# Moving the modulation-row loads ahead of other transfers in one DMA-issuing loop of a two-layer diffusion kernel

**Profiler page.** How to read it: one execution, slowest core, us unless ns; L and a number is a source line. 1 busy time by engine, 2 the same in 40 slices (tenths; PEclk the granted TensorE clock), 3 DMA queues, 4 the chain that set the end, 5 groups by cost and what they waited for, 6 DMA issues and landing times. The chain is left out here.

```text
span 3790.7 us, 48339 instructions
## 1 busy us (share of the span) xinstructions
PE 3382.2 (89%) x18430; PEld 3136.1 (83%) x18430; DVE 1830.6 (48%) x2323; ACT 1110.1 (29%) x1765; POOL 802.6 (21%) x393
## 2 busy tenths in 40 slices
PE   2688869999999999988898799999999999888889
PEld 1566669798889999976788798888989999867889
DVE  7645533345445474267543232544543762377351
ACT  2344443244434112122111232433432111122111
POOL 3222112112211121121122221121121211112123
PEclk9998989999999999999999899999999999999999
DMA  6444342333221474365443433332223664466434
GB/s 205 147 133 134 123 153 103 98 83 86 82 70 51 169 258 173 133 220 202 149 150 132 154 124 117 86 91 63 78 70 102 239 223 142 160 203 201 155 115 158
DMA packets 210550, 524.37 MB, mean 138 GB/s; under 512 B 36388, under 2 KB 84133, under 8 KB 208966
## 3 DMA queue, kind: packets, MB, share of 16 engines
q1 hardware_dynamic: 201382, 462.72, 36.7%
q10 hardware_dynamic: 8960, 58.73, 4.7%
HBM read 392.69 MB, written 155.73 MB: 145 GB/s over the span
## 5 line engine op out<-in xcount | busy, mean ns | idle before, releaser
L2090 PE MATMUL ps<-hh,w_high 128*128 128x384 f32 x1152 | 415.9, 361 | 5.5 <-ACT attn_fout L2241 4.4
L2090 PE MATMUL ps<-hh,w_low 128*128 128x384 f32 x1152 | 395.9, 344 | 0.0
L2090 PE MATMUL ps<-hl,w_high 128*128 128x384 f32 x1152 | 394.8, 343 | 0.0
L1309 PE MATMUL ps<-hh,w_high 128*128 128x384 f32 x1344 | 310.6, 339 | 7.2 <-PEq L116 7.2
L1309 PE MATMUL ps<-hl,w_high 128*128 128x384 f32 x1344 | 306.5, 335 | 0.0
L1309 PE MATMUL ps<-hh,w_low 128*128 128x384 f32 x1344 | 306.3, 335 | 0.0
L2400 DVE TENSOR_REDUCE attn_nmax<-ps 128x1 f32<-128x1280 f32 x144 | 195.4, 1357 | 152.3 <-PE ps L2113 152.3
L2420 DVE TENSOR_TENSOR attn_wl<-ps,attn_wh 128x512 fp32r<-128x512 f32 (+2 forms) x200 | 117.5, 587 | 290.3 <-ACT attn_wh L2277 290.3
L1309 PEld LDWEIGHTS ps<-hh,w_high 128*128 128x128 f32 x1344 | 240.2, 189 | 11.6 <-POOLq L1415 7.8
L2267 ACT ACTIVATE low<-ps,attn_nmax 128x1280 f32<-128x1280 f32 x144 | 176.6, 1227 | 232.6 <-DVE attn_nmax L2400 232.6
L1309 PEld LDWEIGHTS ps<-hh,w_low 128*128 128x128 f32 x1344 | 240.8, 189 | 0.0
(11 more groups left out here) (291 smaller groups left out, 7583.3 us busy)
## 6 DMA issues: line engine op xcount, KB each, us to landing
tables<-in_dft_conv ACTq DMA_DIRECT2D x64, 512.0 KB, 5.3
gates<-attn_fout SPq DMA_DIRECT2D x144, 192.0 KB, 2.2
branch_gate<-gates SPq DMA_DIRECT2D x48, 576.0 KB, 4.0
w_raw<-in_w_mg ACTq DMA_DIRECT2D x48, 512.0 KB, 4.1
mixin_grow<-in_w_ada SPq DMA_DIRECT2D x48, 512.0 KB, 3.7
conv_dh<-tables SPq DMA_DIRECT2D x96, 256.0 KB, 2.9
conv_dl<-tables SPq DMA_DIRECT2D x96, 256.0 KB, 3.2
aux<-qk SPq DMA_DIRECT2D x64, 288.0 KB, 6.0
```

Of the source, the lines that this page charges most:

```text
L1309: last = pe.matmul(dst, w[:, b, k, :], x[:, k, cols], start=(k == 0 and n == 0), stop=(k == KD - 1 and n == 2))
L2090: last = pe.matmul(ps[:, X_BANK, 0:CH], w[:, j % 2, k, :], x[:, k, (c % 3) * CH:(c % 3 + 1) * CH], start=(k == 0 and n == 0), stop=(k == K ...
```

**Timings so far.**

| | us |
|---|---|
| median of 3 runs | 3782.48 (3782.23 to 3792.22) |
| profiled execution, its own time | 3792.22 |
| its span in the profile | 3790.7 |
| TensorE matmul busy | 3382.2 (89%) |
| VectorE busy | 1830.6 (48%) |
| ScalarE busy | 1110.1 (29%) |
| GpSimd busy | 802.6 (21%) |

**Computes.**

```python
def trunk_layer(x, cond, p, lam, lam_init, rope, ctx_k, ctx_v):
    mod = jax.nn.silu(cond) @ p['w_ada'] + p['b_ada']        # shift, scale, gate
    shift, scale, gate = jnp.split(mod[:, None, :], 3, axis=-1)
    h = rms_norm(x, p['norm_g']) * (1.0 + scale) + shift
    proj = h @ p['w_in']
    hy_u, hy_z, q, k, v, at_z, pl_u, pl_z, mg = jnp.split(proj, cuts, axis=-1)
    y_hy = hyena_branch(hy_u, p) * jax.nn.silu(hy_z)   # starts with a 3-tap convolution of hy_u
    ...
    y_pl = pool_branch(pl_u, p) * jax.nn.silu(pl_z)
    ...
    return x + gate * out, kv
```

**Modification.** In SyncE's loop over the tiles, the loads of `w_ada` blocks 2t and 2t+1, which stood behind the store of the convolved tile t-1, now stand ahead of that store, and at step t the blocks 2t+2 and 2t+3 are loaded. The wait inside `load_ada(i)`, until VectorE has used block i-2, is unchanged.

```diff
                 for t in range(T_END):
                     if 3 <= t + 2 < T_END:
                         load_w(t + 2) if t >= 1 else None
+                    for i in (2 * t + 2, 2 * t + 3):
+                        if i < NA:
+                            load_ada(i)
                     if t == T_Z - 2:
                         load_y(0)
                         load_y(1)
                     if CT <= t - 1 < T_PL:
                         store_conv(t - 1)
-                    for i in (2 * t, 2 * t + 1):
-                        if 2 <= i < NA:
-                            load_ada(i)
```

**Outcome.** Run time went up by 3.1%.

The kernel after takes 3904.51 us (median, 3897.84 to 3906.85); the kernel before, beside it, 3786.87 us (3782.23 to 3792.22). The ratio is 1.0307, with a 95% interval of 1.0285 to 1.0330: 118 us slower. The profiled span is 3907.8 us with a mean granted TensorE clock of 0.945 (before: 3790.7 and 0.958).

A forecast was written before the change was run, and what follows sets the result against it. A once-per-tile cycle through the late weight load was to replace TensorE's 12.48 us pace: 18.7 us, 68 us more in eleven tiles, less 9 given back, 59 a layer, 118 in two; 3898 us, range 3865 to 3940.

The forecast's parts named there:

- the conv stores add nothing: SyncE's conv stores, now also behind the wait for VectorE, were said to lie inside the cycle and add 0 us.
- a cycle closes once per tile: Mixer stage: weight load t+3 leaves one VectorE tile later, so a loop closes every tile, not every two; 6.2 us more each.
- The length of the cycle: VectorE's tile, issue, landing, cast and eviction in the mixer stage, summed to 18.7 us against TensorE's 12.48.
- VectorE 9.9: Cycle term: VectorE's work on one mixer tile, 9.9 us.
- issue 1.5: Cycle term: issue of the modulation load, two stores and the weight load, about 1.5 us.
- landing 5: Cycle term: the weight load's landing, about 5 us, estimated between 3.7 (modulation loads) and 7.0 (weights before).
- cast and eviction 2.2: Cycle term: ScalarE's weight cast and its eviction before VectorE's next tile, 2.2 us.
- Excess: Time the cycle adds over TensorE's pace: 6.2 us in each of eleven tiles (weights 3 to 13), 68 us a layer.
- what TensorE gives back: TensorE, a tile ahead of the eviction, was said to return about 9 us a layer, leaving 59.
- the banks and ScalarE's idle time do not absorb it: Rejects the rival that double-buffered banks and ScalarE's 10.29 us idle per tile keep the span at 3782 us; same: 0.05.

**Why the prediction was right.**

The main cause: SyncE issues its transfers in one order, and the change put a wait for VectorE's current tile ahead of the next weight load. That closed a cycle once per tile: VectorE's tile, weight load, ScalarE's cast and eviction, VectorE's next tile. It is longer than TensorE's tile, 18.6 us on average against 12.48, and cost 118 us. With the deeper modulation loads kept, but the weight load and the conv store issued ahead of them, the kernel took 3781.14 us, the time of the kernel before (ratio 0.9998, 0.9984 to 1.0013). The forecast was 118 us more, and 117.6 were measured; most of the 7 us between 3898 and 3904.51 is that the kernel before took 3786.87 us beside the changed one and 3782.48 when the forecast was made; 118 us on top of that would also have been 3900, not 3898. The step that held least well is that the conv stores add nothing.

- **That a cycle closes once per tile.** The prediction said that the weight load of tile t+3 would leave after VectorE's tile t, when ScalarE already wants it, and that ScalarE's order (cast ahead of eviction) passes the delay back to VectorE. So it was: twelve casts of layer 0 waited for their weights, 180.7 us in all, where before ScalarE had waited for TensorE. With the weight load alone put ahead of the modulation loads, the kernel took 3814.50 us: three quarters of the loss were gone.
- **The length of the cycle.** Forecast 18.7 us: VectorE 9.9, issue 1.5, landing 5, cast and eviction 2.2 (these terms add up to 18.6). One measured turn had 9.83, 1.64, 5.57 and 2.22. The mean over the eleven turns was 18.6 us (1285.32 to 1489.43 in layer 0), but of two kinds: about 17.5 us in the first five, which have no conv store, and 19.5 in the other six. Issue and landing took about 0.7 and 4.5 us in the first five, and 1.6 to 2.3 and 5.3 to 6.5 us in the six with stores. The forecast of 1.5 and 5 lies between the two kinds and describes neither of them, so that the mean came out within 0.1 us is in part luck.
- **Excess and what TensorE gives back.** Forecast 68 us of excess in a layer less 9 given back. Measured: the eleven turns took 204.1 us against 137.2, so 66.9 more, and from the last convolved tile to the table load 6.6 us came back (58.6 us against 65.2). Net 60.3, forecast 59. The excess was forecast 1 us too high and the give-back, for which no working was given, 2 us too high; the two errors cancel in part.
- **That the banks and ScalarE's idle time do not absorb it.** ScalarE's 10.29 us of idle were not spare time for a late load, since VectorE's tile with cast and eviction is 12.1 us by itself, and the load's issue and landing come on top. With one block of modulation rows loaded early in place of two (the weight load leaves after the first modulation of VectorE's tile and not after the second, 2.6 us sooner) the kernel took 3856.93 us, so the loss follows the length of the cycle.
- **That the conv stores add nothing.** This held less exactly than it was put. The wait for a late store is hidden inside the larger cycle: VectorE never waited for one in the changed kernel. But they make its turns longer. Their issue between VectorE's end and the weight load costs 1 us a turn: 19.5 us against 18.4 with the stores put back ahead of the modulation loads (that kernel took 3892.52 us; its ratio of 1.0290 and the 1.0307 of the change have overlapping intervals). The weights' landing is also 1.1 us longer on average in the turns with stores; that the stores' traffic does this was not tested by itself. And the hidden wait is real: with the weight load alone moved out of its way, it cost 30 us by itself, a turn of about 17 us in the last tiles of each layer. The expectation for that kernel had reckoned 13.9 us and a lag that the banks would absorb. VectorE's next start came 5.42 us after the store's issue; such stores landed in 2.7 us before the change and in 4.9 there, and 14.7 of the 28.9 us lost in a layer were absorbed.
- **TensorE's clock.** The prediction left it out. In the kernel after, the granted clock fell within the slowed tiles, as rows of busy time by stretch show (us; stretch, its length, then busy time and count of TensorE matmuls, its weight loads, VectorE, ScalarE and GpSimd; granted clock; DMA share; GB/s). Before:

```profile
1377.00:1401.00 24.00, 24.00 (x141) 24.00 (x140) 18.41 (x21) 4.38 (x8) 4.80 (x2) 1.00 0.73 266
```

After:

```profile
1377.00:1401.00 24.00, 17.52 (x94) 17.20 (x93) 14.07 (x19) 2.19 (x4) 2.34 (x1) 0.86 0.42 142
```

  Inside it, also after:

```profile
1391.00:1393.00 2.00, 0.00 (x0) 0.00 (x0) 1.10 (x1) 0.86 (x3) 2.00 (x1) 0.50 1.03 360
1393.00:1395.00 2.00, 1.80 (x6) 1.81 (x7) 1.97 (x2) 0.00 (x0) 0.14 (x1) 0.50 0.41 164
```

  TensorE stood idle, waiting for the next tile's high and low parts, from about 1386.7 to 1393.2. In that pause the granted clock went from 1.00 (2.4 GHz) to 0.50 (1.2 GHz); from 1397 to 1401 it was 1.00 again. This is a companion of the loss and no second cause: the casts in the slowed tiles waited for the weights' DMA and not for TensorE, and TensorE still stood idle for GpSimd's low parts, 43.1 us in ten waits of layer 0, so it was done early even at that clock.

```profile
PE ps L1309 <- POOL w_low L1418: 43.1, 10, 6.5
```

**What to carry to other kernels.**

A queue that issues in program order makes every wait in it a wait of all transfers behind it. Before a prefetch is made deeper, ask when its buffer comes free, and which transfer stands behind that wait; then add up the loop through that transfer and compare it with the pace of the busiest engine. Put the load that feeds the busiest engine ahead of loads whose buffers come free late, and look for a second loop of the same kind under the first: here it held a quarter of the loss and showed only when the first was gone.

**What the runs showed of the hardware.**

VectorE's first convolution step over 1154 elements took 0.88 us when it started while GpSimd was idle, and 1.86 to 1.93 us when it started during GpSimd's subtraction of 2.3 to 2.4 us, as it does in every tile before and after the change. In the kernel with the weight load alone put ahead of the modulation loads, a step that takes 1.42 us elsewhere took 3.55 when it started at 1387.37, just behind a subtraction that ran from 1387.30 to 1389.70; it ended 1.22 us after that. The Trainium skill, page "SBUF — State Buffer", section "SBUF: two separate sides", has the two engines share one pair of ports under an exclusive lock, when the VectorE instruction runs in a two-port mode or has two SBUF inputs (the latter only against a GpSimd instruction that reads SBUF): the one that starts first holds the pair for its whole instruction, and the other blocks. The rows agree in the main: the two slowed steps end 0.6 us (the first step, 1391.89 to 1393.75, behind a subtraction from 1390.80 to 1393.14) and 1.22 us after the subtraction, which is most of the 0.88 and 1.42 us that they take alone. Which port mode the first step runs in, no row shows. It played no part in the difference between the two kernels, whose VectorE tiles are 9.89 and 9.83 us, but in that kernel, whose turn of 16.95 us waits for the conv store, it is seen in VectorE's tile of 10.98 us, where the first step took 1.0 us less and the slowed one 2.1 us more.
